# The adaLN norms of a two-layer trunk applied behind the transposition, with per-partition scale and shift

### What is the reference?

```python
def rms_norm(x, g):
    y = x * lax.rsqrt(jnp.mean(x * x, axis=-1, keepdims=True) + EPS)
    return y * g

for l in range(DEPTH):                                   # DEPTH = 2
    mod = jax.nn.silu(c) @ w_mod[l] + b_mod[l]           # w_mod[l]: 1024 x 6144
    sh1, sc1, g1, sh2, sc2, g2 = jnp.split(mod[:, None, :], 6, axis=-1)
    h = rms_norm(x, norm_mix_g[l]) * (1.0 + sc1) + sh1
    x = x + g1 * hybrid_mixer(h, ...)                    # h @ w_in, attention, gates, w_out
    h = rms_norm(x, norm_ffn_g[l]) * (1.0 + sc2) + sh2
    f = swiglu(h, ...) if l == 0 else moe_swiglu(h, ...) # D_FF 2816; 8 experts of 3584, top 2
    x = x + g2 * f
return rms_norm(x, final_norm_g)
```

### What does the change do?

The norm is applied behind the transposition. x is turned by a true matmul with a diagonal that holds each token's factor, so the turned tile already carries it; scale and shift then stand per partition (`mcol`) and are applied by ScalarE as it leaves PSUM. They come from `mod` by eight matmuls of one column each. Each norm factor is worked out per token tile, and half of the squares are summed earlier. The eight blocks of the turned tile are handed on singly, and the first two weight units of mixer and dense take them block by block. The last two units of a stage are ordered so that token tile 0 closes first. The start stage has no broadcast sums and no gain loads; the bias inputs are loaded first, two narrow matrices later. The token-major h that the experts gather is finished by GpSimd beside the router.

```diff
-    woven, done = [("gain", None, dict(src="norm_ffn_g", l=l))], 0
-    if l + 1 < DEPTH:
-        todo.insert(len(todo) - 8, ("gain", None, dict(src="norm_mix_g", l=l + 1)))
+    woven, done = [], 0
+    if l + 1 == DEPTH:
+        woven.append(("gain", None, dict(src="norm_ffn_g", l=l)))
...
+    order = [(kb, half) for kb in range(KB) for half in range(2)]
+    if (l, part) == (0, 0):
+        order = [(kb, half) for half in (1, 0) for kb in range(KB)]
+    ops = [("mod", Unit(view[:, kb:kb + 1, part * 2048 + half * UM:part * 2048 + (half + 1) * UM], (1, UM),
+                        mod=(l, part, kb, half)), {}) for kb, half in order]
+    return ops + [("mod_sum", None, dict(l=l, part=part, n=n)) for n in range(4) if row_part(l, part, n)]
+def row_part(l, part, n):
+    return (part, n) in ((1, 0), (1, 1), (2, 2), (2, 3)) or l == 1 and part > 0
...
-        self.segment("start", start[:8] + [("gain", None, dict(src="norm_mix_g", l=0))] + start[8:12] +
-                     [("x", None, {})] + start[12:])
+        self.segment("start", start[:5] + [("x", None, {})] + start[5:])
...
-        def rstd(E, step, dst, src, tmp, width, size):
-            y, s_ = stat[:, dst:dst + width], stat[:, src:src + width]
-            a_, t = stat[:, tmp:tmp + width], stat[:, tmp + 2:tmp + 2 + width]
-            step(E.tensor_scalar(a_, s_, 1.0 / size, EPS, ALU.mult, ALU.add))
-            step(E.tensor_scalar(y.bitcast(I32), a_.bitcast(I32), -0.5, float(0x5F3759DF), ALU.mult, ALU.add))
-            step(E.tensor_scalar(a_, a_, -0.5, None, ALU.mult))
-            for _ in range(3):
-                if width == 1:
-                    step(E.tensor_scalar(t, y, y, a_, ALU.mult, ALU.mult))
-                    step(E.tensor_scalar(y, t, 1.5, y, ALU.add, ALU.mult))
-                else:
-                    step(E.tensor_tensor(t, y, y, ALU.mult))
-                    step(E.tensor_tensor(t, t, a_, ALU.mult))
-                    step(E.scalar_tensor_tensor(y, t, 1.5, y, ALU.add, ALU.mult))
+        def rstd(step, TS, y, h, t):
+            step(TS(y.bitcast(I32), h.bitcast(I32), -0.5, float(0x5F3759DF - (1 << 22)), ALU.mult, ALU.add))
+            for _ in range(2):
+                step(TS(t, y, y, h, ALU.mult, ALU.mult))
+                step(TS(y, t, 1.5, y, ALU.subtract, ALU.mult))
+            step(TS(t, y, y, h, ALU.mult, ALU.mult))
+            return TS(y, t, 1.5, y, ALU.subtract, ALU.mult)
...
+            def sub_norms(l):
                 for t in range(2 * A_HEADS):
                     pool.wait_ge(sub_sum, 8 * l + t + 1)
-                    rstd(g, step, SR, SS, 26, 1, 2 * HD)
-                    g.tensor_copy(stat[:, SR:SR + 1], stat[:, SR:SR + 1]).then_inc(sub_rstd, 1)
-            pool.wait_ge(hl_done, 1)
-            pool.wait_ge(turned, 24)
+                    h, y = stat[:, SS:SS + 1], stat[:, SR:SR + 1]
+                    step(g.tensor_scalar(h, h, 0.5 / (2 * HD), 0.5 * EPS, ALU.mult, ALU.add))
+                    rstd(step, g.tensor_scalar, y, h, stat[:, 26:27]).then_inc(sub_rstd, 1)
...
+            pool.wait_ge(misc_read, plan.part_ready[1, 2])
+            for i in range(NT):
+                pool.wait_ge(x_hat, i + 1)
+                for half in range(2):
+                    c_ = slice(half * 512, (half + 1) * 512)
+                    g.tensor_tensor(htok[:, i, c_], htok[:, i, c_], A2[:, c_], ALU.mult).then_inc(h_step, 1)
+                    pool.wait_ge(h_step, 2 * i + half + 1)
+                    g.tensor_tensor(htok[:, i, c_], htok[:, i, c_], SH2[:, c_], ALU.add).then_inc(h_ready, 1)
+            pool.wait_ge(hl_done, 1)
...
+            def squares(i, half):
+                c_ = slice(half * 512, (half + 1) * 512)
+                at_ = SQ + 2 * i + half
+                A(htok[:, i, c_], x[:, i, c_], ACT.Square, scale=0.5, accum_out=stat[:, at_:at_ + 1]).then_inc(sq_done, 1)
+            def norm_high(n):
+                def rounded(kb):
+                    act.wait_ge(xt_scaled, KB * n + kb + 1)
+                    A(ht_hi[:, kb, :], scaled[:, kb % 4, :], copy).then_inc(hx_high, 1)
+                act.wait_ge(col_ready, 2 * n + 2)
+                for kb in range(KB):
+                    act.wait_ge(xt_done, 2 * KB * n + KB + (kb | 1) + 1)
+                    if kb >= 4:
+                        act.wait_ge(hx_low, KB * n + kb - 3)
+                    at_ = (kb % 2) * S
+                    A(scaled[:, kb % 4, :], ps[:, XT[n][kb // 2], at_:at_ + S], ACT.Identity,
+                      bias=mcol[:, n, 1, kb:kb + 1], scale=mcol[:, n, 0, kb:kb + 1]).then_inc(xt_scaled, 1)
+                    if kb:
+                        rounded(kb - 1)
+                rounded(KB - 1)
...
+                for dst, src in bias_loads:
+                    act.dma_start(dst, src).then_inc(bias_in_landed, 16)
                 for dst, src in loads:
                     act.dma_start(dst, src).then_inc(consts_landed, 16)
-            act.wait_ge(consts_landed, 16 * len(loads))
-            A(wf_hi[:], wf[:], copy).then_inc(consts_split_hi, 1)
-            A(wr_hi[:], wr[:], copy).then_inc(consts_split_hi, 1)
...
+            def x_over(i):
+                act.wait_ge(diag_made, NT * 3 + i + 1)
+                A(htok[:, i, :], x[:, i, :], copy, scale=stat[:, RS + i:RS + i + 1]).then_inc(x_hat, 1)
+            norm_high(0)
+            act.dma_start(bias[:, 0:2 * A_HEADS, :], toeplitz(0, 2 * A_HEADS)).then_inc(bias_landed, 16)
+            small_parameters()
+            mixer(0)
+            norm_high(1)
+            act.wait_ge(late_landed, 32)
+            A(wf_hi[:, 1], wf[:, 1], copy).then_inc(consts_split_hi, 1)
+            A(wr_hi[:], wr[:], copy).then_inc(consts_split_hi, 1)
+            act.dma_start(bias[:, 0:2 * A_HEADS, :], toeplitz(0, 2 * A_HEADS)).then_inc(bias_back, 16)
+            dense()
+            norm_high(2)
+            mixer(1)
+            x_over(0)
+            norm_high(3)
+            x_over(1)
...
+            def sum_columns(n, j):
+                part, half = (SCALES, SHIFTS)[j][n]
+                if n == 0:
+                    pe.wait_ge(mod_used, 8 * (j + 1))
+                else:
+                    pe.wait_ge(mod_used, 16 * (3 * (n // 2) + part + 1))
+                if SUMS[n][j] == 7:
+                    pe.wait_ge(misc_read, plan.last_misc["start" if n == 0 else f"mix{n // 2}"])
+                for kb in range(KB):
+                    c0 = half * D + kb * P
+                    last = mm(ps[:, SUMS[n][j], j * KB + kb:j * KB + kb + 1], mod[:, part, c0:c0 + P], ones[:, 0:1],
+                              start=True, stop=True)
+                last.then_inc(col_sums, 1)
+            def turn_x(n):
+                for i in range(NT):
+                    pe.wait_ge(diag_made, NT * n + i + 1)
+                    for kb in range(KB):
+                        for j in range(2):
+                            if XT[n][kb // 2] == SUMS[n][j] and i == 0:
+                                pe.wait_ge(col_ready, 2 * n + 1 + j)
+                        at_ = (kb % 2) * S + i * P
+                        mm(ps[:, XT[n][kb // 2], at_:at_ + P], x[:, i, kb * P:(kb + 1) * P], diag[:, i, :],
+                           start=True, stop=True).then_inc(xt_done, 1)
...
+            def first_two(n, banks, weights):
+                for kb in range(KB):
+                    pe.wait_ge(hx_low, KB * n + kb + 1)
+                    for bank, (wh, wl) in zip(banks, weights):
+                        last = product(ps[:, bank, 0:S], (wh[:, kb, :], wl[:, kb, :]),
+                                       (ht_hi[:, kb, :], ht_lo[:, kb, :]), kb == 0, kb == KB - 1)
+                        if kb == KB - 1:
+                            last.then_inc(units_done, 1)
...
+                        if kind == "out" and a["n"] == 1 and a["k0"] >= KB - 4:
+                            closing.append((a["k0"], wh, wl))
+                            for i in range(NT * (len(closing) == 2)):
+                                tok = slice(i * P, (i + 1) * P)
+                                for k0, ch, cl in closing:
+                                    for k in range(nk):
+                                        last = product(ps[:, i, 0:width],
+                                                       (hi[:, k0 + k, tok], lo[:, k0 + k, tok]),
+                                                       (ch[:, k, :], cl[:, k, :]), False, k0 + k == KB - 1)
+                                    if i:
+                                        last.then_inc(units_done, 1)
+                                if i == 0:
+                                    last.then_inc(tile0_done, 1)
+                            continue
...
-                for n in range(4):
-                    mm(ps[:, n, :], zero_r[:], ht_hi[:, 0:2, :].rearrange("p k t -> p (k t)"), start=True, stop=False)
...
+                for kb in range(KB):
+                    pe.wait_ge(hx_low, 3 * KB + kb + 1)
```

(229 more changed lines are left out.)

160 lines of the change are left out of this document (81 added, 79 removed).

### What did one profiled run look like?

How to read it: one execution, slowest core, us unless ns; L and a number is a source line. 1 busy time by engine, 2 the same in 40 slices (tenths; PEclk the granted TensorE clock), 3 DMA queues, 4 the chain that set the end, 5 groups by cost and what they waited for, 6 DMA issues and landing times.

```text
span 2050.7 us, 30778 instructions
## 1 busy us (share of the span) xinstructions
PE 1895.6 (92%) x9990; PEld 1597.5 (78%) x9990; DVE 1552.1 (76%) x1918; ACT 1230.6 (60%) x1544; POOL 105.7 (5%) x187
## 2 busy tenths in 40 slices
PE   0889999989997989998699999999999999999996
PEld 0668987679996789876588888888888888888885
DVE  5665668565556765675779898998989999898996
ACT  1345444445553544444368787787877878787783
POOL 1044000000000340000000000000000000000000
PEclk9899999989998999999889999999999999999998
DMA  6975568546664764674479999999999999999991
GB/s 207 298 243 162 180 191 281 163 147 186 187 192 131 219 181 134 183 229 151 166 243 381 328 378 369 334 378 320 386 346 354 377 320 382 335 372 375 323 382 71
DMA packets 329360, 542.58 MB, mean 265 GB/s; under 512 B 22435, under 2 KB 142025, under 8 KB 329289
## 3 DMA queue, kind: packets, MB, share of 16 engines
q1 hardware_dynamic: 318498, 536.42, 76.1%
q10 hardware_dynamic: 10632, 5.21, 1.0%
q0 software_dynamic: 160, 0.04, 0.0%
HBM read 540.51 MB, written 1.09 MB: 264 GB/s over the span
## 4 chain that ended last, share of the span: by engine, by line
PE 83%; DVE 8%; issue 3%; POOL 2%; ACT 2%; ACTq 2%; DMA 1%; DVEq 0%; SPq 0%
PE ps L1096 25%; PE ps L1098 24%; PE ps L1097 24%; PE ps L1371 2%; ACTq L857 2%; PE ps L1244 1%; PE ps L1199 1%; DVE w_lo L1483 1%; PE ps L1351 1%; PE ps L1263 1%; DVE mod L1493 1%; POOL stat L631 1%; PE ps L1219 1%; ACT w_hi L897 1%; DVE merged L1597 1%
## 5 line engine op out<-in xcount | busy, mean ns | idle before, releaser
L1696 DVE TENSOR_TENSOR e_lo<-e_raw,e_hi 128x1024 fp32r<-128x1024 f32 x672 | 786.4, 1220 | 29.9 <-ACT e_hi L1005 13.4
L1005 ACT ACTIVATE e_hi<-e_raw 128x1024 fp32r<-128x1024 f32 x672 | 705.0, 1062 | 164.9 <-PE ps L1098 164.9
L1096 PE MATMUL ps<-e_hi,xg_hi 128*128 128x512 f32 x896 | 355.2, 396 | 1.4 <-issue 1.4
L1098 PE MATMUL ps<-e_hi,xg_lo 128*128 128x512 f32 x896 | 350.1, 391 | 0.0
L1097 PE MATMUL ps<-e_lo,xg_hi 128*128 128x512 f32 x896 | 349.8, 390 | 0.0
L1483 DVE TENSOR_TENSOR w_lo<-raw,w_hi 128x1024 fp32r<-128x1024 f32 x184 | 219.5, 1199 | 111.0 <-ACT w_hi L897 107.1
L1096 PE MATMUL ps<-ht_hi,w_hi 128*128 128x256 f32 x864 | 252.3, 292 | 9.1 <-DVE w_lo L1483 9.1
L1097 PE MATMUL ps<-ht_lo,w_hi 128*128 128x256 f32 x864 | 248.1, 287 | 0.0
L1098 PE MATMUL ps<-ht_hi,w_lo 128*128 128x256 f32 x864 | 247.9, 287 | 0.0
L897 ACT ACTIVATE w_hi<-raw 128x1024 fp32r<-128x1024 f32 x184 | 188.9, 1034 | 64.5 <-PE ps L1098 51.5
L1098 PEld LDWEIGHTS ps<-e_hi,xg_lo 128*128 128x128 f32 x896 | 168.8, 188 | 36.2
(11 more groups left out here) (212 smaller groups left out, 2383.9 us busy)
## 6 DMA issues: line engine op xcount, KB each, us to landing
e_raw<-in_w_exp_gate SPq DMA_DIRECT2D x224, 512.0 KB, 5.4
e_raw<-in_w_exp_up SPq DMA_DIRECT2D x224, 512.0 KB, 5.8
e_raw<-in_w_exp_down SPq DMA_DIRECT2D x224, 512.0 KB, 5.2
raw<-in_w_in SPq DMA_DIRECT2D x136, 512.0 KB, 5.2
raw<-in_w_mod SPq DMA_DIRECT2D x96, 512.0 KB, 5.1
raw<-in_w_ff_gate SPq DMA_DIRECT2D x22, 512.0 KB, 4.7
raw<-in_w_ff_up SPq DMA_DIRECT2D x22, 512.0 KB, 4.0
raw<-in_w_ff_down SPq DMA_DIRECT2D x22, 512.0 KB, 4.4
```

Source lines behind the costliest of these rows:

```text
L1005: A(e_hi[:, hl, :], e_raw[:, slot, :], copy).then_inc(e_high, 1)
L1096: mm(dst, lhs[0], rhs[0], start=start, stop=False)
L1098: return mm(dst, lhs[1], rhs[0], start=False, stop=stop)
L1696: TT(e_lo[:, k % HE, :], e_raw[:, k % RE, :], e_hi[:, k % HE, :].bitcast(F32), ALU.subtract)\
```

### What were the times without the change?

| | |
|---|---|
| median of 3 runs | 2049.89 us (2049.64 to 2050.68) |
| the profiled execution | 2052.47 us, its span 2050.7 us |
| TensorE busy | 1895.6 us (92%) |
| VectorE busy | 1552.1 us (76%) |
| ScalarE busy | 1230.6 us (60%) |
| GpSimd busy | 105.7 us (5%) |
| chain that ended last, by engine | PE 83%, DVE 8%, issue 3%, POOL 2%, ACT 2%, ACTq 2%, DMA 1% |
| granted TensorE clock, mean | 0.966 |

### What was expected?

TensorE was taken to bound the kernel inside stages, idle at the start and three stage changes; gains 24 + 9.5 + 10 + 4 + 4 + 3 = 54.5 us, taken as 51, gave 1999 us, range 1981 to 2015.

### Faster or slower?

Change in run time: +0.49%.

The changed kernel takes 2060.79 us (median of 5 runs, 2055.01 to 2064.55) against 2049.89: a ratio of 1.0049, 95% interval 1.0034 to 1.0065, 11 us slower. The forecast was 1999 us. The first has 2055.01 us and is the fastest of its runs.

What follows compares the result with a forecast made beforehand.

Steps and rivals of the forecast that it cites:

- Start: First product of mixer 0 at about 45 us instead of 69.17, without broadcast sums and gain loads: gain 24 us.
- Mixer 0 to dense: Stage change with 17 us without a product, cut to about 6.5 us: gain 10.5, less 1 for pacing.
- 6.5 us plus pacing: Stage change after: x update, squares, short steps, turned blocks, scaling to low part; ScalarE's two operations per block add 1 us.
- Dense to mixer 1: Stage change with 20 us in the chain, token tile 1's last products in its first 2.5: gain 10 us.
- Mixer 1 to the experts: Gather waits for the later of routing and token-major h: gain 4 us.
- 14 + 5 + 5 us: Before the gather: norm, turning and router end near 14, routing takes 5, low part of h and rank about 5.
- The risk the forecast named: GpSimd's eight 128x512 steps at some 8 us each instead of about 1: gather held 60 us longer, about 2060 us.
- GpSimd's head norms: GpSimd holds 2% of the chain, mostly head norms; eight steps for ten: gain 4 us.
- Fewer broadcast sums: Mixer 0: eight fewer broadcast sums of 0.86 us, against the column sums: gain 3 us.

Runs made afterwards that it cites:

- the typical changed run: The changed kernel run again with no edit, its second trace standing for the typical run: 2060.42 us.
- run 152: Not a run number: the changed kernel with no edit, second trace of 2060.42 us, had TensorE's lower clock for 152 us.
- the first trace: Trace of the changed kernel with no further edit, the fastest of its runs: 2055.01 us, against 2049.89 us for the kernel before.

### Why was the prediction wrong?

It forecast 1999 us, 51 us faster than 2049.89; measured were 2060.79 us, 11 us slower. The main cause is one step: that TensorE would start with the first block of the turned tile. The forecast put the weights at nothing there, but each stage's two opening weight units were still rounded behind the whole norm, on the same two in-order engines, ScalarE and VectorE, that now also carry the norm out block by block. At mixer 1 TensorE stood 8.1 us until 647.03 us for a weight's low part, while the first block was ready at 639.1 us and the eighth at 644.0. With the rounding of the opening units moved ahead of the norm, and nothing else, the kernel took 2033.79 us, 27 us less than changed as it was, and 0.8% below the kernel before (ratio 0.9922, interval 0.9905 to 0.9938). So this step alone decides between slower and faster. It is 27 of the 62 us between forecast and measurement; the other 35 are spread over the terms below and what stays open. The order can be read in the program: in ScalarE's, the norm's call stands before the mixer's, whose first act is to round its weights.

Point by point:

- **Start.** The forecast was a first product at about 45 us instead of 69.17; it came at 55.7, a gain of 13.5 us instead of 24. The modulation was done at 41.6 us, so the transfers left room for 45. The missing terms are behind that: column sums 2 us, eight blocks at about 0.75 us each on ScalarE, small parameters 1.6, and 3.5 for the two weight units. With the weights ahead it came at 47.0 us.
- **Mixer 0 to dense.** Forecast 6.5 us plus pacing from the last product of one stage to the first of the next, instead of 16.8; measured 18.3. Three terms were mis-sized. The turning took 4.1 us instead of 0.6, since TensorE turns all eight blocks of token tile 0 before the first of tile 1: 20 of its 32 matmul records stand ahead of the first complete pair of blocks, at 0.21 us each. Scaling, rounding and low part were counted for one block; ScalarE's part of all eight, 6 us, stood on the path. The weights, 3.5 us, were left out. With the weights ahead it was 10.3 us.
- **Dense to mixer 1.** Forecast a gain of 10 us; the lead fell from 7.8 us at the last gated product to 1.7 at the next stage's first. The end of dense was taken as unchanged, but x was complete 15.3 us after the last gated product instead of 10.6. Two things are in it. VectorE works out the factor of token tile 0 ahead of its last update of tile 1, 2.6 us. And TensorE, held back until both last down units are ready, has its first results for VectorE 6.5 us after the last gated product instead of 4.8, with half clock in these products. With the two units taken one by one again, and nothing else, it was 13.6 us, without half clock, and the kernel took 2057.61 us, 3 us less, with intervals that overlap; so what the hold costs in time is not shown.
- **Mixer 1 to the experts.** Forecast a gather 4 us sooner; from x complete it came after 31.0 us instead of 27.1. The forecast's own terms, 14 + 5 + 5 us against the 30.0 of the kernel before, would even have given 6. The first of them failed: the routing began 20.7 us after the last product and not at 14, behind the turning and two low parts of expert weights, which took 3.7 us beside GpSimd's work on h. From the routing's start to the gather it took 11.8 us instead of 8.5: 2.3 us for two more low parts ahead of the choice matrices, and 1.0 for one subtraction that grew beside GpSimd. The low part of h (2.3 us) ran beside TensorE's rank products and cost nothing. With the two low parts moved behind the choice matrices, and nothing else, 1.5 us came back in a single run. The risk the forecast named, GpSimd's eight steps at some 8 us each, did not occur: they took 1.3 to 2.2 us. That the time it named for this case, about 2060 us, is the measured one is chance.
- **GpSimd's head norms,** eight steps for ten: forecast 4 us. Their busy time fell from 89 to 82 us over 16 norms, 0.46 us each, and GpSimd's share of the chain rose from 2% to 3%: the six steps of the iteration, which stayed, took 54 us in all instead of 45. No gain is seen, and no kernel was run for it alone.
- **Fewer broadcast sums:** forecast 3 us. In mixer 0 the lead fell, from 13 us to 10 and 7 in the two traces. What the forecast left out is that four bias loads had moved from the start into the middle of mixer 0, on ScalarE's queue. They held ScalarE for 5.3 us; with these loads issued by GpSimd instead, and nothing else, the kernel took 2055.34 us, 5 us less. What the fewer sums brought was not measured alone.
- **The end.** From the last gather to the end it took 33.4 us instead of 31.5. The final norm by token tile works out its two factors one after the other on VectorE; that this is the cause is not shown, as no kernel was run for it alone. It was not forecast.
- **The clock.** The forecast had no term for it. The changed kernel's two traces differ by 5.4 us of span and by 21 us in half clock, with the stretches from x complete to the next product or gather equal within 0.5 us. The kernel before had 139 us of half clock, the typical changed run 152 and the one with the weights ahead 115.

The chance of 0.96 for faster rested on a sum in which each stage change was worked out for data alone, without the second operand of the same product. What remains open is how the rest divides. In mixer 0 the changed kernel loses 7 us of lead between 336 and 366 us of the time before (16.0 to 9.3 in the first trace, 24.5 to 17.8 with the weights ahead). The traces, of the changed kernel as of that with the weights ahead and that with the bias loads on GpSimd, show one wait there that the kernel before does not have, 4.3 us of TensorE for VectorE:

```profile
354.62 1.28 DVE L1679 SCALAR_TENSOR_TENSOR mod<-raw,cs,mod 128x1024 f32<-128x1024 f32 x1
356.56 0.45 PE L1399 MATMUL ps<-ident,o_tok 128*128 128x128 f32 x1 [4.34 <-DVE o_tok L1759]
```

VectorE takes two units of the modulation ahead of the `o_tok` that TensorE waits for, where the kernel before takes none between the same low parts, and the products behind the wait ran at half clock. No kernel was run for that order, so its share is not shown.

### What carries over to other kernels?

A product starts when its later operand is ready: before a chain is shortened, the other operand's chain must be followed on the same engines in program order, and work that waits for nothing put ahead of work that waits. Handing blocks on singly gains nothing at an opening where the consumer waits for something behind the last block. Loads moved out of a start stage have to be followed to where they are issued, since an engine's queue that issues them holds that engine's computation.

### What did the runs show of the hardware?

Short VectorE instructions grew when they met GpSimd. The diagonal, 128x128, took 0.29 us alone and 1.53 us beside a memset of GpSimd:

```profile
634.52 1.82 POOL L799 MEMSET mod<- 128x2048 f32 x1
634.90 1.53 DVE L1638 TENSOR_SCALAR diag<-ident,stat 128x128 f32<-128x128 f32 x1
```

A subtraction of 128x2 took 1.20 us instead of the 0.16 of the kernel before (first line), until GpSimd's 128x512 operation beside it ended:

```profile
1020.23 0.16 DVE L1669 TENSOR_TENSOR route<-top_v 128x2 f32<-128x2 f32 x1
```

```profile
1018.50 1.26 POOL L864 TENSOR_TENSOR merged<-merged,mod 128x512 f32<-128x512 f32 x1
1018.58 1.20 DVE L1856 TENSOR_TENSOR route<-top_v 128x2 f32<-128x2 f32 x1
```

The Trainium skill, page SBUF — State Buffer, section SBUF: two separate sides, says that VectorE and GpSimd share one port pair as an exclusive lock that is held for a whole instruction, and that the other one blocks fully; of VectorE's operations it names those in a two-port mode and, against a GpSimd operation that reads SBUF, those with two inputs in SBUF. By that rule the trace agrees: both short instructions end within 0.1 us of GpSimd's, while VectorE's MAX8 at 1017.42 us, of one input, took its usual 0.17 us beside a GpSimd product that ran from 1016.18 us for 2.24.

Issuing was not free for the engine that did it: four transfers of 2.5 MB in all, in rows of 1 KB, kept ScalarE from its next instruction for 5.3 us.

The granted clock differed after idle stretches that were alike. In mixer 0 TensorE stood idle for 2.87 us in the first trace and for 2.88 us in the second ahead of the same products. Behind it the first stayed at full clock (1.00 over 176 to 183 us), and the second fell to half clock (0.64 over 177 to 184 us), where a product took 0.21 us instead of 0.12. Runs of this one program took from 2055.01 us at a mean granted clock of 0.968 to 2064.55 us at 0.961.
